# A two-layer diffusion backbone: layer 0 turns, modulates and splits its activations tile by tile, with an earlier norm load, another engine for eight small copies and a tree of branch marks

### What is the reference?

```python
def ada_modulation(cond, w_ada, b_ada):
    m = jax.nn.silu(cond) @ w_ada + b_ada
    return jnp.split(m[..., None, :], 6, axis=-1)

def swiglu(h, wg, wu, wd):
    return (jax.nn.silu(h @ wg) * (h @ wu)) @ wd

# one layer l, latent tokens xs (context tokens xp alike, with their own modulation)
hs = xs * (1 + s_sc1) + s_sh1
...
mix_s = mixer_output(a_q, a_k, a_v, b_q, b_k, b_v, lam, lam_init, diff_subln[l], w_out[l])
xs = layer_norm(DEEPNORM_ALPHA * xs + s_g1 * mix_s, ln_gain[l, 0], ln_bias[l, 0])
hs = xs * (1 + s_sc2) + s_sh2
ffn_s = channel_mixer(l, hs, w_ffn_gate, w_ffn_up, w_ffn_down, ...)
xs = layer_norm(DEEPNORM_ALPHA * xs + s_g2 * ffn_s, ln_gain[l, 1], ln_bias[l, 1])
```

### What was edited?

In layer 0, `turn_x_tile(i)` turns one token tile of x into that tile's own two PSUM banks: tile 0 after tile 1's output projection, tile 1 after tile 2's, tile 2 in dense step 1. `modulate_tile(i)` on ScalarE modulates the eight blocks of the tile and copies the high part in one instruction; `tile_rest(i)` on VectorE makes the rest, for tiles 0 and 1 within the residual of the next tile, where it would wait for GpSimd's power. The four gate expansions of layer 0 move into dense step 0 and into banks 0 to 3. The three changes beside it: gain and bias of the norm after the dense part are loaded into buffers of their own ahead of the dense steps, and its residual waits for each tile's last down product and not for the last of all; the four copies of layer 1's first modulation expansions move from VectorE, between the residual's tiles, to ScalarE; the nine branch marks of the expert loop are reached by a binary tree of comparisons.

```diff
+        ln_par_dense = [qkv_flat[:, 6144:7168], gate2_rows[:, :, :].rearrange("p a d -> p (a d)")]
...
-                for k in range(len(VARIANTS)):
-                    with eng.If(variant == k):
+                def hint(lo, hi):
+                    if lo == hi:
                         ahead.append(eng.mark_branch_hint_location())
+                        return
+                    mid = (lo + hi) // 2
+                    with eng.If(variant < mid + 1):
+                        hint(lo, mid)
+                    with eng.If(variant > mid):
+                        hint(mid + 1, hi)
+                hint(0, last)
...
+                    pool.wait_ge(ada_expanded, 16)
+                    load_ln(0, 1)
                     load_params(1)
-                    pool.wait_ge(gu_mm, DENSE)
...
+            def modulate_tile(i):
+                cd = min(i, 1)
+                act.wait_ge(x_turned, i + 1)
+                act.wait_ge(ada_exp_copied, 12)
+                for kc in range(KD):
+                    src = ps[:, 2 * i + kc // 4, P * (kc % 4):P * (kc % 4) + P]
+                    ins = act.activation(hT[:, kc, P * i:P * i + P], src, ACT.Identity, bias=mod[:, 2, kc, cd:cd + 1],
+                                         scale=mod[:, 3, kc, cd:cd + 1])
+                ins.then_inc(modulated, 1)
+                act.wait_ge(modulated, i + 1)
+                act.activation(ffn_in_hi[:, :, P * i:P * i + P], hT[:, :, P * i:P * i + P], ACT.Copy).then_inc(input_hi, 1)
...
                     copy_ada_row(l, j)
+                    if l:
+                        act.wait_ge(ada_expanded, 16 + j + 1)
+                        act.activation(mod[:, j // 2, 4 * (j % 2):4 * (j % 2) + 4, :],
+                                       ps[:, 7, 0:8].rearrange("p (k a) -> p k a", a=2), ACT.Identity,
+                                       bias=cst[:, C_ONES:C_ONES + 1] if j >= 2 else 0.0).then_inc(ada_exp_copied, 1)
...
+                    modulate_tile(0)
+                    modulate_tile(1)
                 copy_second_gate(l)
...
-            def residual(l, which, source, waits, between=lambda i: None):
+            def residual(l, which, source, waits, between=lambda i: None, meanwhile=lambda i: None):
...
-                    rstd_of(1, 1.0, mv[:, 1:2])
+                    rstd_of(1, 1.0, mv[:, 1:2], lambda: meanwhile(i))
...
-                         lambda i: dve.wait_ge(out_mm, 6 * l + 2 * i + 2))
-                modulate(l, 1)
+                         lambda i: dve.wait_ge(out_mm, 6 * l + 2 * i + 2),
+                         lambda i: tile_rest(0) if l == 0 and i == 1 else None,
+                         lambda i: tile_rest(1) if l == 0 and i == 2 else None)
...
-                    def next_expansions(i):
-                        for k in ([0], [1], [2, 3])[i]:
-                            copy_expansion(1, k)
                     residual(l, 1, lambda i: ps[:, 2 * i:2 * i + 2, :],
-                             lambda i: dve.wait_ge(chunk_done, NCH), next_expansions)
+                             lambda i: dve.wait_ge(tile_done, i + 1) if i < NT - 1 else dve.wait_ge(chunk_done, NCH))
...
+            def turn_x_tile(i):
+                pe.wait_ge(x_ready, i + 1)
+                for kc in range(KD):
+                    ins = pe.transpose(ps[:, 2 * i + kc // 4, P * (kc % 4):P * (kc % 4) + P], x[:, i, P * kc:P * kc + P], ident)
+                ins.then_inc(x_turned, 1)
...
                         ins.then_inc(out_mm, 1)
-                for k in range(12, 16):
-                    ada_expand(l, k)
+                    if l == 0 and i:
+                        turn_x_tile(i - 1)
...
+                            if s < NT:
+                                pe.wait_ge(input_lo, 14 + s + 1)
                             gate_up(s, 0)
+                        if s == 0:
+                            pe.wait_ge(modulated, 2)
+                            for k in range(12, 16):
+                                ada_expand(l, k)
                         if s:
                             turn_hidden(s - 1, s - 1)
+                        if s == 1:
+                            turn_x_tile(2)
                         if s < DENSE:
                             gate_up(s, 1)
+                        if s == 1:
+                            pe.wait_ge(ada_exp_copied, 16)
+                        if s == 2:
+                            pe.wait_ge(modulated, 3)
```

More of the change, by code:

```diff
@@ L175 @@
 WEIGHT_PARTS = PROJ_HALVES + 3 * NCH
-ACT_PARTS = 8 + 6 + 8
+ACT_PARTS = 8 + 6 + NT
 def ada_expands_before(j):
@@ L287, in build @@
         y_acc = o
+        ln_par_first = [qkv_flat[:, 6144:7168], cache_a[:, :, :].rearrange("p a d -> p (a d)")]
+        ln_par_dense = [qkv_flat[:, 6144:7168], gate2_rows[:, :, :].rearrange("p a d -> p (a d)")]
         ln_par_end = [cache_a[:, :, :].rearrange("p a d -> p (a d)"), gate2_rows[:, :, :].rearrange("p a d -> p (a d)")]
@@ L358, in build @@
         chunk_done = sem("chunk_done")
+        tile_done = sem("tile_done")
+        x_turned = sem("x_turned")
+        modulated = sem("modulated")
         router_loaded = sem("router_loaded")
@@ L429, in build, with ln_rows @@
         dense_gu = 19
+        def ln_rows(e):
+            return {0: ln_par_first, 1: ln_par_dense, 3: ln_par_end}.get(e, [ln_par[:, 0, :], ln_par[:, 1, :]])
         def piece_view(k, w=512):
@@ L462, in ffn_part, with parts_at @@
             return gu_ring[:, k, c], gu_ring_parts[:, k, c], hi
+        def parts_at(s):
+            return [3] if s == 1 else [4, 5] if s == 2 else [s + 3] if s + 3 < DENSE else []
         def expert_loop(eng, at_top, run):
@@ L595, in load_ln @@
             def load_ln(l, which):
-                dst = ln_par_end if l and which else [ln_par[:, 0, :], ln_par[:, 1, :]]
+                dst = ln_rows(2 * l + which)
                 pool.dma_start(dst[0], ln_gain[l, which].partition_broadcast(P)).then_inc(ln_loaded, 16)
@@ L635, in _ @@
                     pool.memset(y_acc[:, :, :], 0.0).then_inc(spread_added, 7)
-                load_ln(l, 1)
                 if l == 0:
                     rstds(3, 1)
+                else:
+                    load_ln(1, 1)
             for i in range(NT):
@@ L694, in split_ffn_weight @@
                 act.activation(hi, value, ACT.Copy).then_inc(weight_hi, 1)
+            def modulate_tile(i):
[9 more added lines that the diff above has]
+                act.activation(ffn_in_hi[:, :, P * i:P * i + P], hT[:, :, P * i:P * i + P], ACT.Copy).then_inc(input_hi, 1)
             def modulate(l, which):
-                h = 2 * l + which
-                hi = None if l and which else ffn_in_hi if which else proj_in_hi
+                h = l + which
+                hi = None if which else proj_in_hi
                 for kc in range(KD):
@@ L772, in copy_second_gate @@
                     k4 = k % 4
-                    act.activation(gate[:, k4 % 2, 512 * (k4 // 2):512 * (k4 // 2) + 512], ps[:, 6 + k % 2, :],
-                                   ACT.Copy).then_inc(ada_exp_copied, 1)
+                    act.activation(gate[:, k4 % 2, 512 * (k4 // 2):512 * (k4 // 2) + 512],
+                                   ps[:, 6 + k % 2 if l else k4, :], ACT.Copy).then_inc(ada_exp_copied, 1)
             def copy_hiddenT(s, k, w):
@@ L827, in _ @@
                     split_ffn_weight(1)
+                    modulate_tile(0)
+                    modulate_tile(1)
                 copy_second_gate(l)
-                modulate(l, 1)
-                if l == 0:
+                if l:
+                    modulate(l, 1)
+                else:
+                    silu(0, 0, FC)
                     split_ffn_weight(2)
[L832 to L836, removed]
+                    for s in range(1, DENSE + 1):
+                        copy_hiddenT(s - 1, s - 1, FC)
+                        if s == 1:
+                            modulate_tile(2)
+                        for q in parts_at(s):
+                            split_ffn_weight(q)
                         if s < DENSE:
@@ L956, in link, with rstd_of @@
                 dve.wait_ge(dve_step, chain[0])
-            def rstd_of(width, mean_scale, src):
+            def rstd_of(width, mean_scale, src, meanwhile=lambda: None):
                 dve.tensor_scalar(var_in[:, 0:width], src, mean_scale, EPS, ALU.mult, ALU.add).then_inc(var_ready, 1)
                 n_rstd[0] += 1
+                meanwhile()
                 dve.wait_ge(rstd_ready, n_rstd[0])
@@ L990, in input_rest, with tile_rest @@
                 dve.tensor_tensor(dst, value, hi.bitcast(F32), ALU.subtract).then_inc(input_lo, 1)
+            def tile_rest(i):
+                part = (slice(None), slice(None), slice(P * i, P * i + P))
+                input_rest(hT_parts[part], hT[part], ffn_in_hi[part])
             def modulate(l, which):
-                h = 2 * l + which
-                hi = None if l and which else ffn_in_hi if which else proj_in_hi
+                h = l + which
```

(61 more changed lines are left out.)

### What does the profiler show before the change?

How to read it: one execution, slowest core, us unless ns; L and a number is a source line. 1 busy time by engine, 2 the same in 40 slices (tenths; PEclk the granted TensorE clock), 3 DMA queues, 4 the chain that set the end, 5 groups by cost and what they waited for, 6 DMA issues and landing times.

```text
span 2002.7 us, 23007 instructions
## 1 busy us (share of the span) xinstructions
PE 1761.5 (88%) x8823; PEld 988.8 (49%) x8824; DVE 597.7 (30%) x1103; ACT 396.8 (20%) x791; POOL 64.6 (3%) x78
## 2 busy tenths in 40 slices
PE   4999889999987989988799977589997699999984
PEld 1774668888854845773244433233333244444321
DVE  1555863333335737661110021111002020000125
ACT  1434522333303435131100010010001010000101
POOL 1010010000000100001000000000000000000001
PEclk8898999999987999969899987689999699999997
DMA  9235442333343455057966779995467943344483
GB/s 337 86 130 202 165 141 95 116 115 121 126 147 106 148 173 197 22 189 289 390 242 219 269 276 390 394 367 211 167 231 249 388 182 139 139 136 145 158 299 132
DMA packets 198815, 401.96 MB, mean 201 GB/s; under 512 B 10888, under 2 KB 51848, under 8 KB 198704
## 3 DMA queue, kind: packets, MB, share of 16 engines
q1 hardware_dynamic: 195712, 390.64, 54.5%
q0 software_dynamic: 2992, 9.77, 1.4%
HBM read 397.48 MB, written 2.88 MB: 200 GB/s over the span
## 4 chain that ended last, share of the span: by engine, by line
PE 74%; SPq 7%; DMA 7%; DVE 6%; issue 3%; ACT 2%; POOL 0%; ACTq 0%; DVEq 0%; POOLq 0%
PE ps L1567 25%; PE ps L1878 15%; PE ps L1922 8%; SPq L531 5%; PE ps L1883 5%; PE ps L1889 4%; PE ps L1838 3%; DMA d_ring<-in_w_moe_up 3%; PE ps L1929 2%; SPq L537 2%; PE ps L1509 2%; DMA qkv<-in_w_moe_up 2%; PE ps L1659 1%; PE ps L1935 1%; DMA gu_ring<-in_w_ada 1%
## 5 line engine op out<-in xcount | busy, mean ns | idle before, releaser
L1427 DVE TENSOR_TENSOR cst<-cst,ps 128x256 f32<-128x256 f32 (+2 forms) x92 | 34.0, 369 | 800.6 <-ACT cst L906 800.6
L1567 PE MATMUL ps<-d_ring_parts,scratch_parts 128*128 128x512 f32 (+1 forms) x444 | 173.0, 390 | 10.8 <-issue 5.0
L1878 PE MATMUL ps<-gu_ring,hT 128*128 128x512 f32 x384 | 172.6, 594 | 0.0
L913 ACT ACTIVATE cst<-ps 128x256 f32<-128x256 f32 (+1 forms) x92 | 31.8, 346 | 627.3 <-PE ps L1905 627.3
L1567 PE MATMUL ps<-gu_ring_parts,scratch_parts 128*128 128x512 f32 (+1 forms) x336 | 129.8, 386 | 0.0
L1567 PE MATMUL ps<-d_ring_parts,hT_parts 128*128 128x512 f32 (+1 forms) x312 | 120.2, 385 | 0.0
L1889 PE MATMUL ps<-gu_ring,hT 128*32 128x256 f32 x960 | 77.1, 468 | 40.5 <-DMA gu_ring<-in_w_moe_up 29.6
L1878 PEld LDWEIGHTS ps<-gu_ring,hT 128*128 128x128 f32 x384 | 70.7, 190 | 83.9 <-issue 83.9
L1567 PE MATMUL ps<-gu_ring_parts,o_parts 128*128 128x512 f32 x264 | 104.7, 397 | 0.0
L1567 PEld LDWEIGHTS ps<-d_ring_parts,scratch_parts 128*128 128x128 f32 x444 | 84.9, 191 | 30.5 <-issue 5.8
L906 ACT ACTIVATE cst<-ps 128x256 f32<-128x256 f32 (+2 forms) x92 | 31.8, 346 | 306.0 <-PE ps L1878 159.0
(11 more groups left out here) (289 smaller groups left out, 2602.0 us busy)
## 6 DMA issues: line engine op xcount, KB each, us to landing
gu_ring<-in_w_ada SPq DMA_DIRECT2D x48, 1024.0 KB, 7.6
gu_ring<-in_w_moe_gate SPq DMA_DIRECT2D x96, 512.0 KB, 8.2
gu_ring<-in_w_moe_up SPq DMA_DIRECT2D x96, 512.0 KB, 9.5
gu_ring<-in_w_moe_down SPq DMA_DIRECT2D x96, 512.0 KB, 7.7
d_ring<-in_w_moe_gate SPq DMA_DIRECT2D x48, 512.0 KB, 10.0
d_ring<-in_w_moe_up SPq DMA_DIRECT2D x48, 512.0 KB, 10.9
d_ring<-in_w_moe_down SPq DMA_DIRECT2D x48, 512.0 KB, 7.8
gu_ring<-in_w_in SPq DMA_DIRECT2D x16, 1024.0 KB, 7.3
```

The lines of the kernel that those rows point to most:

```text
L1427: dve.tensor_tensor(hid_e[0:rows, k % 2, 0:f], hid_e[0:rows, k % 2, 0:f], ps[0:rows, 6 + k % 2, f:2 * f], ALU.mult).then_inc(hid_ready, 1 ...
L1567: ins = pe.matmul(out, a, w, start=(start and n == 0), stop=(stop and n == 2))
L1878: ins = pe.matmul(ps[:, bank, :].rearrange("p (a f) -> p a f", a=2), hT[:, kc, P * g:P * g + P], wt[:, :, FC * h:FC * h + FC], start=st, s ...
```

### How long did it take before?

| what | value |
|---|---|
| time, median of 3 runs (lowest to highest) | 1999.36 us (1995.69 to 1999.76) |
| profiled execution: time, span | 2004.51 us, 2002.7 us |
| granted TensorE clock, mean over the span | 0.926 |
| TensorE busy | 1761.5 us, 88% of the span |
| TensorE weight loads | 988.8 us, 49% |
| VectorE busy | 597.7 us, 30% |
| ScalarE busy | 396.8 us, 20% |
| GpSimd busy | 64.6 us, 3% |
| chain that ended last, by engine | PE 74%, SPq 7%, DMA 7%, DVE 6%, issue 3%, ACT 2% |

### What happened to the run time?

Change in run time: -1.6%.

The kernel after the change takes 1967.08 us (median of 4 runs, 1964.0 to 1972.27) beside 1999.13 us before: a ratio of 0.9843, with a 95% interval of 0.9818 to 0.9868: 1.6% faster, clear of the noise. The span of the profiled execution falls from 2002.7 to 1967.2 us, and its mean granted clock goes from 0.926 to 0.935.

A forecast was written before the change was run, and what follows sets the result against it. TensorE was taken to set the end, with the change acting where the chain leaves its products. Savings of 8.5 us, 17 us and 4 us summed to 29.5 us, giving 1970 us, between 1960 and 1981 us.

The forecast's parts named there:

- the three places: Output projection to dense steps, end of the dense part, step between experts: where 29.5 us in all come free.
- between the output projection and the dense steps: Layer 0: products of tiles 0 and 1 cover the last tile's norm; 28.4 us become 18.3 us plus waiting, 8.5 us free.
- The 24 turns: Layer 0, after the output projection: TensorE still does 24 transposes at 0.25 us, 6.1 us.
- The four expansions: Layer 0, before the dense steps: four gate expansions still cost TensorE 3.3 us.
- VectorE waiting on ScalarE: Layer 0's residual: VectorE waits for ScalarE's copies, 1.5 us by estimate.
- 36 products: Behind layer 0's output projection: 36 products still cost TensorE 8.9 us at the projection's rate.
- The end of the dense part: Before layer 1's first projection: early norm rows and ScalarE's copies let modulation pieces follow each other; 17 us come free.
- the start of the modulation pieces: End of the dense part: pieces start directly after the last down product, from about 577 us.
- Each piece: Layer 1's modulation pieces: some 6 us each, 3.6 us for the rows, the rest estimated for bias, copies and expansion.
- From the fourth piece to the first projection: Layer 1: splitting and modulation keep their length; before, rows started at 612.6 us and the first projection at 632.2 us.
- The step between experts: Expert loop, TensorE's issue: six or seven comparisons instead of nine save 0.5 us for each of eight experts, 4 us.
- The strongest way to slower: Expert part, 1,130 us: granted clock falling 3% from 0.926 would cost 35 us, giving 2005 us; slower had chance 0.03.

### Why was the prediction right in its total and wrong in two of its terms?

The forecast was 1970 us, in a range of 1960 to 1981, with 0.95 for faster; measured were 1967.08 us. The direction and the three places hold. The total holds by luck: two terms of the sum were mis-sized, one 6.2 us too low and one 6.1 us too high, and the two errors cancelled.

**The main cause, between the output projection and the dense steps: forecast 8.5 us, measured 14.7 us in the trace** (12.2 us with the old turn put back alone, where the whole kernel took 1981.58 us against 1967.33 us beside it). The mechanism was named rightly: products of the first two tiles cover the last tile's norm and modulation, and the first 36 gate and up products end 13.1 us after the projection and not 28.4 us. With the tile-by-tile form kept and the dense steps held back until all tiles were split, 12.4 us were lost again and the kernel took 1981.26 us; so the overlap is the gain, not the shorter form. The size was wrong in these pieces:

- The 24 turns were put at 0.25 us each, 6.1 us, from three that took 0.76 us at a granted clock of 0.63, the last one's whole length among them. In the kernel after eight take 0.87 to 0.89 us at 1.00, so all 24 cost 2.7 us. The four expansions took 3.7 us and not 3.3, which takes 0.4 us back.
- 1.5 us were set aside for VectorE waiting on ScalarE. It waits 0.67 us once, under products; TensorE waits for 0.19 us. Nothing of it reached the end.
- 36 products were put at 8.9 us; they take 8.4 us, because TensorE no longer stands still ahead of them and keeps a granted clock of 1.00, where the kernel before had 0.76 and took 11.04 us.
- The projection itself took 1.6 us less after (33.94 us for its 144 products, without the turn within it, against 35.50), which the forecast did not have. In the one trace of the kernel before, its first 4 us ran at 0.54 to 0.63 of the clock; after, it was 1.00 from the start. With the old turn put back the projection took 33.96 us too, so the tile-by-tile turn is not what did it: 13 us of the 14.7 are the turn's.

**The end of the dense part: forecast 17 us, measured 10.9 us.** From the second half of the last dense step to layer 1's first projection it took 58.1 us before and 47.2 us after. The wrong step is the start of the modulation pieces. It was taken as about 577 us, as if the 12 products at 574.1 us were the last. They were the last gate and up half, and the down products of the last two steps, with a turn between them, follow: the pieces could start only at 583.8 us on the same scale. TensorE's timeline of the kernel before shows it; gate and up products read `hT_parts` or `o_parts`, down products `scratch_parts`:

```profile
576.50 0.39 PE L1567 MATMUL ps<-qkv_parts,hT_parts 128*128 128x512 f32 x1
576.73 0.40 PE L1567 MATMUL ps<-qkv_parts,scratch_parts 128*128 128x512 f32 x1
...
579.52 0.38 PE L1680 MATMUL ps<-cst,scratch 128*128 128x128 f32 x2
...
583.50 0.40 PE L1567 MATMUL ps<-qkv_parts,scratch_parts 128*128 128x512 f32 x1
583.83 1.93 PE L1509 MATMUL ps<-gu_ring,small 128*32 128x512 f32 x16
```

That took 6.8 us from the term. Each piece took some 5.5 us on average and not 6, which gave 1.6 us back: the 3.6 us for a piece's rows had been read where the granted clock was 0.53, and in the kernel after two pieces run their rows in 1.85 and 1.92 us at 1.00 and two in 3.38 and 3.22 us at 0.55 and 0.57. From the fourth piece to the first projection it took 21.1 us and not 19.6: the copies that moved to ScalarE stand ahead of its splits of the projection weights, so it waits for the fourth expansion and starts splitting 1.9 us after that piece's rows are done (588.35 to 590.28 us), where before it started 0.5 us after (617.11 to 617.62 us). Four other traces that left this part as changed took 45.4 to 49.0 us for the stretch of 47.2 us, so its size is known to some 2 us. The clock goes with it: 45.4 to 45.6 us where at most one of the four groups of rows took over 3 us, 47.2 us with two, 49.0 us with three. That the bias load and VectorE's copies were both on the path was right: putting the late load and VectorE's copies back together cost 10 to 12 us, and the copies alone about 5 us in their trace.

**The step between experts: forecast 4 us, measured 4.3 us of idle time on TensorE.** With the marks tested one after the other again the idle time ahead of the next expert rose from 22.5 to 26.8 us over seven changes of expert, and the expert part became about 6 us longer. The forecast spread 0.5 us evenly; in fact three changes win over 1 us and the last, 4.1 us long, wins nothing. The tree makes six comparisons, or eight for two of the nine variants, not six or seven. The Trainium skill, "Advanced Engine Details and Errata", section Control Flow Timing, gives some 108 ns for a compare-and-branch; an estimate from it, for nine comparisons against six or eight, is at most 0.3 us for each change. The 0.6 us that the traces show on average is more, and the measurement decides. Why the saving is so uneven stays open.

**The strongest way to slower,** a lower granted clock in the expert part, did not come: from the first expert product to the end the mean is 0.92 before and after.

What remains of the 35.5 us by which the two spans differ is 1.7 us ahead of the output projection and 3.7 us in layer 1 ahead of the experts. That last stretch, with the same work in it, took 276.2 to 281.2 us in the traces of the kernels tried, so nothing there is put down to the change. The stretch ahead of the projection took 239.9 to 244.0 us in the same traces, beside 243.9 us before, and the same holds for it.

### What carries over to other kernels?

Where a norm over tokens stands between two rows of products, hand it on tile by tile: the products of the first tiles hide the last tile's norm, and TensorE comes out of the gap at full clock, which here made 36 products 2.7 us shorter on top. Before pricing such a gap, find the last product of the stage by its operands, not the last long piece on the chain, since the chain leaves an engine at the point where another one's wait ends; and price short instructions from a place where they run back to back, and at the granted clock that they will have. At a loop's jump look at the engine's own idle time at every turn, as the chain shows only some of them.

### What did the runs show of the hardware that was not expected?

- Eight 128x128 turns of f32 back to back take 0.87 to 0.89 us at a granted clock of 1.00, 0.11 us each, though one of them by itself lasts 0.27 us. Eight 128x128 modulations on ScalarE in a row take 2.91 us, 0.36 us each, though one by itself lasts 0.45 to 0.49 us.
- TensorE's clock is low behind a hole of 16 to 17 us in which it was busy for 7.3 to 8.8 us: 36 products then take 10.2 to 11.0 us at a mean granted clock of 0.76 to 0.83, where others take 8.37 us at 1.00. It did so with either form of the turn, so it is the hole that counts.
- The idle time of TensorE at the jump to the next expert is 2.5 to 4.1 us with the tree and 3.1 to 4.2 us with the comparisons in a row, and a tree instead of a row of comparisons takes over 1 us from it at some jumps and none at others.
